# Softmax weights scaled on ScalarE, with the reciprocals taken ahead of VectorE's copies

**Profiler page.** The page is one execution under the profiler, slowest core; times in us unless marked ns, Lnnn a source line. Parts: engine busy times, 40 slices in busy tenths (PEclk is TensorE's granted clock), DMA queues, the critical chain, the costliest instruction groups (busy, mean ns, idle before and its releaser), DMA issues.

```text
span 442.2 us, 8323 instructions; the slowest of 8 cores (433.5 to 442.2 us)
## 1 busy us (share of the span) xinstructions
PE 421.7 (95%) x3627; PEld 391.7 (89%) x3627; DVE 203.1 (46%) x391; ACT 88.7 (20%) x187; POOL 33.8 (8%) x68
## 2 busy tenths in 40 slices
PE   8599999999998999899999999999999999999992
PEld 8466766999997899779997999997999999999992
DVE  0335549898963845685591373326650000000025
ACT  1222338331112521134012320004000000000004
POOL 0000000000001000533430000203100000000000
PEclk9699999999999999999999999999999999999998
DMA  7999992806965996716999999999953999999001
GB/s 201 264 291 290 276 306 42 270 17 202 341 205 144 356 292 250 264 46 227 293 325 322 335 319 345 332 338 342 342 199 110 316 328 325 321 339 356 2 0 52
DMA packets 16421, 109.70 MB, mean 248 GB/s; under 512 B 3736, under 2 KB 6496, under 8 KB 9856
## 3 DMA queue, kind: packets, MB, share of 16 engines
q1 hardware_dynamic: 14352, 102.77, 70.8%
q0 software_dynamic: 976, 4.85, 3.5%
q10 hardware_dynamic: 1056, 1.54, 1.1%
HBM read 107.37 MB, written 1.75 MB: 247 GB/s over the span
## 4 chain that ended last, share of the span: by engine, by line
PE 77%; DMA 11%; DVE 6%; ACT 3%; ACTq 1%; issue 1%; SPq 0%; DVEq 0%
PE ps L1183 26%; PE ps L1382 17%; PE ps L1394 9%; PE ps L1153 7%; PE ps L1071 6%; DMA hx<-in_x 5%; DMA cst<-in_cst 3%; DMA slot<-in_ada 3%; PE ps L1359 2%; PE ps L1235 2%; PE ps L1222 1%; DVE slot L765 1%; DVE adasum L765 1%; PE ps L1058 1%; PE ps L1326 1%
## 5 line engine op out<-in xcount | busy, mean ns | idle before, releaser
L1183 PE MATMUL ps<-hown,slot 128*128 128x136 f32 (+2 forms) x704 | 84.6, 280 | 0.0
L1183 PEld LDWEIGHTS ps<-hown,slot 128*128 128x128 f32 x704 | 83.4, 189 | 0.5 <-issue 0.4
L1382 PE MATMUL ps<-h,slot 128*128 128x136 f32 x640 | 75.9, 279 | 0.0
L1382 PEld LDWEIGHTS ps<-h,slot 128*128 128x128 f32 x640 | 74.9, 190 | 0.2 <-issue 0.2
L984 DVE TENSOR_TENSOR ff<-ps,sil 128x272 f32<-128x272 f32 x11 | 4.9, 442 | 93.6 <-PE ps L1382 84.9
L1394 PE MATMUL ps<-ff,slot 128*128 128x136 f32 x352 | 42.6, 279 | 0.0
L1394 PEld LDWEIGHTS ps<-ff,slot 128*128 128x128 f32 x352 | 41.6, 190 | 0.0
L1153 PE MATMUL ps<-wvhi,hhi 128*128 128x260 f32 x128 | 36.7, 287 | 0.0
L765 DVE SCALAR_TENSOR_TENSOR slot<-slot,ct 128x512 f32<-128x512 f32 x49 | 36.5, 745 | 0.0
L765 DVE SCALAR_TENSOR_TENSOR adasum<-slot,ct,adasum 128x512 f32<-128x512 f32 x49 | 36.5, 745 | 0.0
L1153 PE MATMUL ps<-wvhi,hlo 128*128 128x260 f32 x128 | 36.3, 283 | 0.0
(11 more groups left out here) (227 smaller groups left out, 533.0 us busy)
## 6 DMA issues: line engine op xcount, KB each, us to landing
slot<-in_gu SPq DMA_DIRECT2D x11, 2048.0 KB, 19.4
slot<-in_ada SPq DMA_DIRECT2D x8, 2048.0 KB, 11.1
slot<-in_g SPq DMA_DIRECT2D x6, 2048.0 KB, 10.4
slot<-in_dn SPq DMA_DIRECT2D x11, 1024.0 KB, 17.0
slab<-in_ada SPq DMA_DIRECT2D x4, 2048.0 KB, 16.3
slot<-in_cv SPq DMA_DIRECT2D x3, 2048.0 KB, 11.5
slot<-in_br SPq DMA_DIRECT2D x3, 2048.0 KB, 16.3
hx<-in_x SPq DMA_DIRECT2D x8, 516.0 KB, 19.8
```

Of the source, the lines that this page charges most:

```text
L1183: m = mm(o, w[:, k, t * P:(t + 1) * P], x[:, k, :], start=k == 0, stop=k == depth - 1)
L1382: m = mm(ps[:, b, (t % 2) * N:(t % 2 + 1) * N], w[:, k, t * P:(t + 1) * P], h2[:, k, :], start=k == 0, stop=k == KD - 1)
```

**Timings so far.**

- time, median of 3 runs: 443.23 us (442.49 to 443.27)
- the profiled execution, its own time: 444.13 us
- its span, slowest core (core 4): 442.2 us; all cores 433.5 to 442.2
- busy, share of the span: PE 95%, DVE 46%, ACT 20%, POOL 8%
- chain that ended last, by engine: PE 77%, DMA 11%, DVE 6%, ACT 3%
- TensorE's mean granted clock, by core: 0.987 to 0.997 of full speed

**Task.**

```python
s = jnp.einsum('bqhd,bkhd->bhqk', q, k).astype(jnp.float32) * (HEAD_DIM ** -0.5)
s = s + jnp.transpose(dq, (0, 2, 1))[..., None] - jnp.transpose(dk, (0, 2, 1))[:, :, None, :]
s = jnp.where(k_pos[None, :] <= q_pos[:, None], s, -jnp.inf)
p = jax.nn.softmax(s, axis=-1)
return jnp.einsum('bhqk,bkhd->bqhd', p.astype(v.dtype), v)
```

**Change tried.** The multiply of the weights by the reciprocal row sums moves from VectorE to ScalarE, right behind the head's exponential. VectorE keeps the reciprocal, now in front of its copies of the head before instead of behind them, and signals it with a new semaphore.

```diff
+            def normalise(h):
+                act.wait_ge(s["inv_done"], h + 1)
+                A.activation(prob[h % 2][:, :], prob[h % 2][:, :], ACT.Copy, scale=rowinv[:, h:h + 1]).then_inc(s["pn_done"], 1)
...
             exp(0)
+            normalise(0)
             exp(1)
...
+            normalise(1)
             for h in range(H):
                 if h + 2 < H:
                     exp(h + 2)
+                    normalise(h + 2)
                 if h >= 2 and h % 2 == 0:
                     attended(h // 2 - 1)
...
-            def normalise(h):
+            def invert(h):
                 dve.wait_ge(s["e_exp"], h + 1)
-                link(V.reciprocal(rowinv[:, h:h + 1], rowsum[:, h:h + 1]))
-                V.tensor_scalar(prob[h % 2][:, :], prob[h % 2][:, :], rowinv[:, h:h + 1], None, ALU.mult).then_inc(s["pn_done"], 1)
+                V.reciprocal(rowinv[:, h:h + 1], rowsum[:, h:h + 1]).then_inc(s["inv_done"], 1)
...
-            normalise(0)
+            invert(0)
...
             for h in range(H):
+                if h + 1 < H:
+                    invert(h + 1)
                 weights_t(h)
-                if h + 1 < H:
-                    normalise(h + 1)
                 if h + 2 < H:
                     scores_max(h + 2)
```

More of the change, by code:

```diff
@@ L300, in build @@
             cc_done cb_done cc_ev u_done cv_done p_done pext_done pooled_done pl_done pl_ev
-            s_done mx_done e_exp pn_done tr_done pt_low pt_high o_done at_done
+            s_done mx_done inv_done e_exp pn_done tr_done pt_low pt_high o_done at_done
             kpg_in vpg_in ss_done smx_done se_done spn_done tr_s zero_done ptrs_done ov_done osum_done fold_done ats_done
```

**After the run.** Run time went up by 0.59%.

The changed kernel took 445.53 us (median of 10 runs) against 442.74 us for the kernel before (10 runs beside them). The ratio is 1.0059, 95% interval 1.0047 to 1.0071: slower by 2.6 us (2.1 to 3.1). One of the ten runs of the changed kernel was slow, 509.28 us with one die's cores at granted clocks of 0.815 to 0.859, and the ratio leaves it out.

What follows compares the result with a forecast made beforehand. TensorE was taken as nearest its limit in the attention stage. A turn of 8.78 us against 7.27, +1.5, paid by three pairs, gives +4.5; less 0.65 for the first wait, net +3.85: 447.1 us, range 445.0 to 449.0.

Steps and rivals of the forecast that it cites:

- Direction and mechanism: Whole kernel: slower by over 0.2%, chance 0.88, as VectorE's copies wait behind the reciprocal for an exponential just started.
- a ring of values, transposes, scores, maximum, exponential, reciprocal, copies and values again: Attention stage, TensorE and VectorE: new order from one values block to the next, 8.78 us against 7.27.
- the turn: Attention stage, values block to values block: 8.78 us against 7.27, so +1.5 us, paid by three pairs.
- the 0.22 us between scores and maximum: In the turn: 0.22 us from the end of TensorE's scores until VectorE's maximum starts.
- not 0.15: In the turn: VectorE's reciprocal, ahead of the copies, adds 0.15 us.
- not 0.20: In the turn: 0.20 us from VectorE's two copies until TensorE's values start.
- the forecast of +3.85 us: TensorE's path: net loss, +4.5 us from three pairs less 0.65 for the first pair's longer wait.
- Nothing behind takes it up: Behind TensorE's attention path: nothing seen with slack to take up the net +3.85 us.
- The 1.7 us: Attention stage: TensorE's three waits for VectorE's scaled weights, 1.7 us in all, the most ScalarE's earlier multiply can remove.
- The rival: Slow-multiply theory of the experiments: ScalarE's 1.15 us pass replacing VectorE's 0.75 us is what costs; no chance given.
- the pass fits: ScalarE, attention stage: its own multiply pass costs about its exponential's 1.12 us and fits, as ScalarE idles there.
- The other side: Copies held up less than TensorE's values and scores cover: only 1.7 us goes, 441.5 us; faster by over 0.2%, 0.07.

**Why the prediction was right, and which term was off.**

A turn is the time from one values block to the next; in a values block TensorE multiplies two heads' values with their transposed weights.

**Main cause.** VectorE works through its queue in order. The change puts each reciprocal, which needs the row sums of an exponential that has just started, in front of the copies of the transposed weights of the head before. VectorE then stands idle 1.27 us ahead of the reciprocal, and TensorE waits 1.70, 1.72 and 1.72 us for the copies ahead of three values blocks: 5.1 us of new waits, against 1.7 us of old ones (for scaled weights) that the change did remove. Moving only the three reciprocals that stand before such copies behind them, everything else as changed, cut the values waits to 0.8 us, and the loss of 2.6 us against the kernel before became a gain of 1.2 us (440.64 us beside 442.1; as ratios, 1.0059 became 0.9972).

The Trainium skill says the same of the queue: in "PSUM — Partial Sum Buffer", section "Engine vs sequencer instructions", the queues of ScalarE, VectorE and GpSimd are strictly first in, first out. The trace agrees: at 192.68 us the copies' input was ready, and they began at 194.04, behind the reciprocal.

**Direction and mechanism: right.** The prediction was slower, 447.1 us (445.0 to 449.0), because the exponential enters a ring of values, transposes, scores, maximum, exponential, reciprocal, copies and values again. That ring is in the trace, and it sets the pace: 8.49 us a turn.

**Size: the mis-sized step is the turn.** It was put at 8.78 us and measured 8.49. The largest part is the 0.22 us between scores and maximum, which measured 0.03 (the scores' last matmul ends at 191.43, the maximum starts at 191.46). The 0.22 came from the trace of before, where VectorE was still multiplying the weights when the scores ended at 191.03, and began the maximum at 191.25 (the first line; the second is used below):

```profile
190.58 0.75 DVE L859 TENSOR_SCALAR prob<-prob,rowinv 128x1024 f32<-128x1024 f32 x1
...
191.39 1.09 PE L1222 MATMUL ps<-cst,prob 128*128 128x128 f32 x8 [0.36 <-DVE prob L859]
```

The change takes that multiply away, so its tail should not have stood in the sum. The reciprocal delayed the copies by 0.08, not 0.15, and values followed the copies by 0.14, not 0.20. Together that is about 0.3 a turn. Three turns give 0.9, and the forecast of +3.85 us becomes +3.0.

**The sum in the stage.** From the first transposes to the third values block the slowest core needed 20.84 us before (180.28 to 201.12) and 23.83 after (180.13 to 203.96): +2.99. Nothing behind takes it up, as the prediction said: from the fourth values block to the end it is 222.4 us before (219.76 to 442.2) and 222.5 after (222.61 to 445.1). The timed difference, 2.6 us (2.1 to 3.1), has 3.0 within its interval. The listed waits alone, 5.1 us less 1.7, would make 3.4. That is too much because an old wait was worth more than is listed: before, the transposes began 0.36 us after the scores' last matmul ended (191.03 to 191.39), and in the changed kernel they begin 0.17 us ahead of that end (191.26 against 191.43), so a listed 0.36 gave back about 0.5. The 1.7 us, which the prediction took for all that could go, were thus put a little low.

| kernel | first transposes to third values block, against before | timed, against before |
|---|---|---|
| the change | +2.99 us | +2.6 us (2.1 to 3.1) |
| ScalarE multiplies, all reciprocals behind the copies | +0.41 us | +0.7 us (0.0 to 1.3) |
| ScalarE multiplies, only the reciprocals of heads 2, 4 and 6 behind | -1.31 us | -1.2 us (-1.9 to -0.5) |

(Stage: the slowest core of each profile, 178.82 to 200.07 us in the second row and 177.75 to 197.28 in the third.)

**The rival.** With ScalarE multiplying and every reciprocal behind the copies, +0.7 us was left and 2.1 us of waits for scaled weights; before it was 1.7. So ScalarE's slower pass is not the main cause. That the pass fits, at about the exponential's cost, was right: 1.15 us against 1.12. The Trainium skill, "ScalarE: Activation LUTs", section "What ACT_TABLE_LOAD costs", puts an ACTIVATE with one [128,1] pointer operand at about 280 ns and 0.833 ns per element; an estimate from that page is 1.13 us for 1024 elements, within 2% of both.

**The other side** of the prediction, a gain to 441.5 us if the copies were not held, did not come about in the change. The kernel with only those three reciprocals behind its copies meets that condition almost fully, and it gained 1.2 us (440.64 us beside 442.1), with 0.8 us of waits left; that side had put the gain at 1.7.

**What to carry to other kernels.**

When an instruction is moved forward in an engine's queue, ask what it waits for and what stands behind it: a 0.16 us reciprocal held 1.29 us of copies back by more than a microsecond, because what it needed came later than what they needed. Order by when the inputs come, turn by turn: where copies of even heads stood behind it, it held nothing back, as VectorE still waited 0.17 us for the transposes after it; where copies of odd heads did, it cost about 1.4 us a turn (8.49 us, against 7.05 with it behind them). When a forecast takes a gap from the trace of before, look at what filled it; if the change removes that, the gap goes too.

**What the runs showed of the hardware.**

With reciprocal and multiply both on VectorE and in front of the copies, the time went up by 8.1 us (6.9 to 9.3), more than the waits explain: 7.6 us of new ones stand where 1.7 us were before. TensorE's granted clock fell in the middle of the stage. Stretches of 2 us on that kernel's slowest core (busy time, matmuls, granted clock, DMA share, GB/s):

```profile
184.00:186.00 2.00, 1.25 (x23) 0.99 0.91 374
186.00:188.00 2.00, 2.00 (x18) 0.50 0.06 24
188.00:190.00 2.00, 2.00 (x10) 0.66 0.00 0
190.00:192.00 2.00, 2.00 (x16) 1.00 0.00 0
...
196.00:198.00 2.00, 2.00 (x26) 0.55 0.00 0
```

and its timeline, the second values block and the transposes behind it:

```profile
195.63 3.18 PE L1235 MATMUL ps<-pt,val 128*64 128x128 f32 x32 [2.50 <-DVE pt L866]
198.75 1.49 PE L1222 MATMUL ps<-cst,prob 128*128 128x128 f32 x8
```

The Trainium skill, "TensorE: Matmul & The Clock Gate", section "What's actually happening", describes such a gate that activity holds open; the trace agrees, with its 0.50 and 1.00. In the changed kernel, with waits of 1.7 us, the clock stood at 1.00 on all cores from 180 to 222 us, so the clock has no part in its 2.6 us.
